# A body of its own for experts with 129 to 160 tokens in a two-layer transformer kernel

### Which function is being tuned?

```python
def swiglu(x, w_gate, w_up, w_down):
    return (jax.nn.silu(x @ w_gate) * (x @ w_up)) @ w_down

def moe_swiglu(x, w_router, w_gate, w_up, w_down):
    logits = (h @ w_router).astype(jnp.float32)
    top_logit, top_e = lax.top_k(logits, TOP_K)
    top_w = jax.nn.softmax(top_logit, axis=-1)
    ...
    # each expert: swiglu of the tokens routed to it, weighted by top_w and added up
```

### Which lines change?

The bound between the third and the fourth kind of expert moves from 192 to 160 tokens. An expert of the third kind keeps its first 128 tokens in three passes. Its further tokens, up to 32, are no longer split: their operands (`xq`, `htq`) are 4-byte values with 32 columns, and the products read the weights from the landing ring (`raw`) and not from the split parts. Four such products, each for another 128 rows of the contraction, go to four column groups of 32; the four partial sums are then added up by copies of ScalarE and additions of VectorE (`fold_first`, `fold_second`, `fold`); those of the down products are added by the combining matmul, for which the selection matrix is written four times (`shifted`). An expert of 161 to 192 tokens would now take two full tiles. Counters that engines wait on count to 6 and 4 a block instead of 4 and 2 (`MSG`, `OK`).

```diff
-KINDS = ((True,), (False,), (False, True), (False, False))
-KIND_LIMITS = (HALF, P, P + HALF)
+QUARTER = P // 4
+SMALL, ONE, MIXED, TWO = range(4)
+KIND_LIMITS = (HALF, P, P + QUARTER)
...
+            def fold_first(e, b, u, p):
+
+                act.wait_ge(unit_used, unit_no(e, b, p) + 1)
+                a.activation(ge[0:HALF, u, 1, :], ps[HALF:P, 6 + u, :], ACT.Copy).then_inc(msg_done, 1)
+
+            def fold_second(e, b, u):
+
+                act.wait_ge(mh_ok, OK * (MOE_BLOCKS * e + b) + 2 - u)
+                a.activation(y_part(0, u)[0:QUARTER], ge[QUARTER:HALF, u, 1, :], ACT.Copy).then_inc(msg_done, 1)
+
+            def mixed_silu(e, b):
+
+                a.activation(ge[:, 0, 0, :], ps[:, 4, :], ACT.Silu)
+                act.wait_ge(mh_ok, OK * (MOE_BLOCKS * e + b) + 3)
+                a.activation(ge[0:QUARTER, 0, 1, :], ge[0:QUARTER, 0, 1, :], ACT.Silu).then_inc(msg_done, 1)
...
                 with act.Fori(1, MOE_BLOCKS) as b:
                     moe_hi(e, b, 2)
                     moe_hi(e, b, 3)
-                    if tiles[-1]:
-                        up_copy(e, b, nt - 1, 1)
+                    fold_first(e, b, 1, 1)
+                    fold_second(e, b, 1)
                     moe_hi(e, b, 4)
                     moe_hi(e, b, 5)
-                    silu(e, b, tiles, 3)
+                    fold_first(e, b, 0, 3)
+                    fold_second(e, b, 0)
+                    mixed_silu(e, b)
                     moe_hi(e, b + 1, 0)
                     moe_hi(e, b + 1, 1)
-                    hT(e, b, tiles)
+                    mixed_hT(e, b)
...
-            link(v.tensor_scalar(eq[:, 0, :], kind, 2.0, float(HALF), ALU.is_equal, ALU.mult))
-            for t in range(T):
-                link(v.tensor_tensor(pos2[:, t, :], pos[:, t, :], eq[:, 0, :], ALU.add))
+            for j in range(1, 4):
+                link(v.tensor_scalar(eq[:, 0, :], kind, float(MIXED), float(QUARTER * j), ALU.is_equal, ALU.mult))
+                for t in range(T):
+                    link(v.tensor_tensor(shifted[j][:, t, :], pos[:, t, :], eq[:, 0, :], ALU.add))
...
+            def fold(e, b, u):
+
+                n = MSG * (MOE_BLOCKS * e + b) + 3 - 2 * u
+                half, quarter = ge[0:HALF, u, 1, :], ge[0:QUARTER, u, 1, :]
+                dve.wait_ge(msg_done, n)
+                v.tensor_tensor(half, ps[0:HALF, 6 + u, :], half, ALU.add).then_inc(mh_ok, 1)
+                dve.wait_ge(msg_done, n + 1)
+                ins = v.tensor_tensor(quarter, y_part(0, u)[0:QUARTER], quarter, ALU.add)
+                if u == 0:
+                    ins.then_inc(mh_ok, 1)
...
+            def mixed_into(u, e, b, p, first=False):
+
+                for a in range(2):
+                    into_unit(u, e, b, p, a, 0, first)
+
+                    def quarter(half):
+                        w = raw[:, BLOCK_UNITS * half + p + a, :]
                         for cc in range(4):
...
+                            o = QUARTER * (4 * a + cc)
+                            last = t_.matmul(ps[QUARTER * cc:QUARTER * cc + QUARTER, 6 + u, :], xq[:, o:o + QUARTER],
+                                             w[:, 512 * cc:512 * cc + 512], start=a == 0, stop=a == 1)
+                        last.then_inc(unit_used, 1)
+
+                    by_half(e, b, quarter)
+
+            def mixed_down(e, b, p, stop=False):
+
                 for a in range(2):
...
+                    down_unit(e, b, p, a, 1, stop)
+
+                    def quarter(half):
+                        w = raw[:, BLOCK_UNITS * half + p + a, :]
+                        for cc in range(2):
+                            o = QUARTER * (2 * a + cc)
                             for q in range(2):
...
+                                at_ = QUARTER * (2 * q + cc)
+                                last = t_.matmul(ps[at_:at_ + QUARTER, 2 + q, :], htq[:, o:o + QUARTER],
+                                                 w[:, cc * D + q * 512:cc * D + q * 512 + 512], start=False, stop=False)
...
+            def mixed(e, before, after):
+
+                mixed_into(1, e, 0, 2, True)
+                mixed_into(0, e, 0, 4)
+                combine(e, before, 2)
...
+                with pe.Fori(1, MOE_BLOCKS) as b:
+                    pe.wait_ge(pt_sb, e + 1)
+                    mixed_into(1, e, b, 0)
+                    pe.wait_ge(mhl_done, MOE_BLOCKS * e + b)
+                    mixed_into(0, e, b, 2)
+                    mixed_down(e, b, 4)
+                    h_transpose(e, b, 2)
```

More of the change, by code:

```diff
@@ L32 @@
 HALF = P // 2
-KINDS = ((True,), (False,), (False, True), (False, False))
-KIND_LIMITS = (HALF, P, P + HALF)
-NONE = len(KINDS)
+QUARTER = P // 4
+SMALL, ONE, MIXED, TWO = range(4)
+KIND_LIMITS = (HALF, P, P + QUARTER)
+NONE = TWO + 1
+MSG, OK = 6, 4
 EPS = 1e-6
@@ L197, in program @@
         lg, eq, mk1, mk2, io8, mm, pos2, mr, pos, cnt = (small8(i) for i in range(10))
+        shifted = (pos, pos2, small8(14), small8(15))
+        xq = area[:, 6400:6400 + KC * QUARTER]
+        htq = rt[:, 256:256 + 4 * QUARTER]
         def x_tile(part, i, c):
@@ L802, in gather_hi, with gather_quarter @@
                 return ins
+            def gather_quarter(e):
+                for c in range(KC):
+                    bank, o = gather_at(1, c)
+                    a.activation(xq[:, QUARTER * c:QUARTER * c + QUARTER], ps[:, bank, o:o + QUARTER], ACT.Copy,
+                                 scale=vec[:, V_FFN + KC + c:V_FFN + KC + c + 1])
             def enter(e, kind):
@@ L808, in enter @@
                 gather_hi(e, 0, range(4)).then_inc(xgh_done, 1)
-                with act.If(kind >= 2):
+                with act.If(kind == MIXED):
+                    act.wait_ge(gath_ps, 2 * e + 2)
+                    gather_quarter(e)
+                with act.If(kind == TWO):
                     act.wait_ge(gath_ps, 2 * e + 2)
@@ L867, in small, with silu, hT, large @@
                 gate_copy(e, b, 0, 3)
-                silu_sum(e, b, 0, 2)
+                silu_sum(e, b, 0, MSG - 2)
                 small_tail(e, b)
[L871 to L886, removed]
-                act.wait_ge(mhT_ps, MOE_BLOCKS * e + b + 1)
[L888 to L892, removed]
+            def silu(e, b, nt, p):
+                act.wait_ge(unit_used, unit_no(e, b, p) + 1)
+                for i in range(nt):
+                    ins = a.activation(ge[:, 0, i, :], ps[:, 4 + 2 * i, :], ACT.Silu)
+                ins.then_inc(msg_done, MSG - 1)
+            def hT(e, b, nt):
+                act.wait_ge(mhT_ps, MOE_BLOCKS * e + b + 1)
+                for i in range(nt):
+                    ins = a.activation(ht[:, 0, 512 * i:512 * i + 512], ps[:, tr_bank(i, nt), :], ACT.Copy)
                 ins.then_inc(msg_done, 1)
-            def large(e, before, tiles):
-                nt = len(tiles)
+            def large(e, before, nt):
                 moe_hi(e, 0, 5)
@@ L901, in large, with mixed_hT, mixed @@
                     act.wait_ge(comb_ps[3], e)
-                if tiles[-1]:
-                    up_copy(e, 0, nt - 1, 3)
                 moe_hi(e, 1, 0)
-                silu(e, 0, tiles, 5)
+                silu(e, 0, nt, 5)
                 moe_hi(e, 1, 1)
-                hT(e, 0, tiles)
+                hT(e, 0, nt)
                 pt_copy(e, nt)
+                with act.Fori(1, MOE_BLOCKS) as b:
+                    for p in range(2, BLOCK_UNITS):
+                        moe_hi(e, b, p)
+                    silu(e, b, nt, 3)
+                    moe_hi(e, b + 1, 0)
+                    moe_hi(e, b + 1, 1)
+                    hT(e, b, nt)
+            def fold_first(e, b, u, p):
+                act.wait_ge(unit_used, unit_no(e, b, p) + 1)
+                a.activation(ge[0:HALF, u, 1, :], ps[HALF:P, 6 + u, :], ACT.Copy).then_inc(msg_done, 1)
[6 more added lines that the diff above has]
+                a.activation(ge[0:QUARTER, 0, 1, :], ge[0:QUARTER, 0, 1, :], ACT.Silu).then_inc(msg_done, 1)
+            def mixed_hT(e, b):
+                act.wait_ge(mhT_ps, MOE_BLOCKS * e + b + 1)
+                a.activation(htq.rearrange("p (c n) -> p c n", c=4),
+                             ps[:, tr_bank(1, 2), :].rearrange("p (c n) -> p c n", c=4)[:, :, 0:QUARTER], ACT.Copy)
+                a.activation(ht[:, 0, 0:512], ps[:, tr_bank(0, 2), :], ACT.Copy).then_inc(msg_done, 1)
+            def mixed(e, before):
+                moe_hi(e, 0, 5)
+                y_out(e, before)
+                act.wait_ge(comb_ps[3], e)
+                fold_first(e, 0, 1, 3)
+                fold_second(e, 0, 1)
+                moe_hi(e, 1, 0)
+                fold_first(e, 0, 0, 5)
+                fold_second(e, 0, 0)
+                mixed_silu(e, 0)
+                moe_hi(e, 1, 1)
+                mixed_hT(e, 0)
+                pt_copy(e, 2)
                 with act.Fori(1, MOE_BLOCKS) as b:
@@ L925, in _ @@
                 enter(e, kind)
[L926 to L932, removed]
```

(219 more changed lines are left out.)

32 lines of the change are left out of this document (15 added, 17 removed).

### What does the profiler show before the change?

The page is one execution under the profiler, slowest core; times in us unless marked ns, Lnnn a source line. Parts: engine busy times, 40 slices in busy tenths (PEclk is TensorE's granted clock), DMA queues, the critical chain, the costliest instruction groups (busy, mean ns, idle before and its releaser), DMA issues.

```text
span 1575.1 us, 21441 instructions
## 1 busy us (share of the span) xinstructions
PE 1406.4 (89%) x6747; PEld 1026.6 (65%) x6748; DVE 1060.3 (67%) x994; ACT 855.3 (54%) x871; POOL 175.8 (11%) x148
## 2 busy tenths in 40 slices
PE   5987899999998788789999888889999999888886
PEld 5976778888777445567777444445788788544442
DVE  4897554445574675366665676776988888776775
ACT  4334444434533565344554666666677677766663
POOL 0690000000000300020000300300400400300000
PEclk9986899999999899989999999999999999999999
DMA  9731145555407499736665899999999899899993
GB/s 321 237 108 54 28 147 187 187 186 186 135 27 294 167 396 394 271 118 220 222 224 197 297 389 395 394 394 395 394 384 336 320 371 373 316 390 394 394 394 137
DMA packets 200605, 424.15 MB, mean 269 GB/s; under 512 B 9887, under 2 KB 46963, under 8 KB 200563
## 3 DMA queue, kind: packets, MB, share of 16 engines
q1 hardware_dynamic: 195732, 419.57, 73.9%
q10 hardware_dynamic: 4830, 4.00, 0.8%
HBM read 422.49 MB, written 1.05 MB: 269 GB/s over the span
## 4 chain that ended last, share of the span: by engine, by line
PE 66%; DVE 17%; ACT 8%; issue 4%; DMA 2%; ACTq 1%; DVEq 1%; POOL 0%; SPq 0%; POOLq 0%
PE ps L1499 14%; PE ps L1500 14%; PE ps L1501 14%; PE ps L1942 8%; PE ps L1943 7%; DVE w_lo L958 7%; ACT w_hi L548 4%; DVE raw L1026 2%; PE ps L1900 2%; DMA raw<-in_moe_w_up 2%; PE ps L2002 2%; PE ps L1988 1%; ACT raw L836 1%; PE ps L1945 1%; PE ps L1944 1%
## 5 line engine op out<-in xcount | busy, mean ns | idle before, releaser
L958 DVE TENSOR_TENSOR w_lo<-raw,w_hi 128x2048 fp32r<-128x2048 f32 x266 | 600.9, 2286 | 160.5 <-ACT w_hi L548 160.3
L548 ACT ACTIVATE w_hi<-raw 128x2048 fp32r x266 | 505.9, 1914 | 133.8 <-PE ps L1943 78.3
L1942 PE MATMUL ps<-w_hi,ra 128*128 128x512 f32 x588 | 245.3, 417 | 82.3 <-DVE w_lo L958 73.7
L1499 PE MATMUL ps<-w_hi,ra 128*128 128x512 f32 (+2 forms) x704 | 274.9, 390 | 12.9 <-issue 5.8
L1500 PE MATMUL ps<-w_lo,ra 128*128 128x512 f32 (+2 forms) x704 | 269.2, 382 | 0.0
L1501 PE MATMUL ps<-w_hi,ra 128*128 128x512 f32 (+2 forms) x704 | 269.0, 382 | 0.0
L1943 PE MATMUL ps<-w_lo,ra 128*64 128x512 f32 x588 | 232.6, 396 | 0.0
L1942 PEld LDWEIGHTS ps<-w_hi,ra 128*128 128x128 f32 x588 | 111.1, 189 | 185.3 <-DVE w_lo L958 135.9
L952 DVE TENSOR_TENSOR w_lo<-raw,w_hi 128x2048 fp32r<-128x2048 f32 x62 | 142.8, 2307 | 93.4 <-ACT w_hi L543 93.4
L1499 PEld LDWEIGHTS ps<-w_hi,ra 128*128 128x128 f32 (+1 forms) x704 | 131.1, 186 | 45.8 <-issue 8.2
L543 ACT ACTIVATE w_hi<-raw 128x2048 fp32r<-128x2048 f32 x62 | 118.5, 1917 | 73.4 <-PE ps L1501 68.5
(11 more groups left out here) (267 smaller groups left out, 1609.6 us busy)
## 6 DMA issues: line engine op xcount, KB each, us to landing
raw<-in_moe_w_up SPq DMA_DIRECT2D x112, 1024.0 KB, 8.8
raw<-in_moe_w_gate SPq DMA_DIRECT2D x112, 1024.0 KB, 8.6
raw<-in_moe_w_down SPq DMA_DIRECT2D x112, 1024.0 KB, 9.8
raw<-in_ffn_w_gate SPq DMA_DIRECT2D x22, 512.0 KB, 3.9
raw<-in_ffn_w_up SPq DMA_DIRECT2D x22, 512.0 KB, 4.8
raw<-in_ffn_w_down SPq DMA_DIRECT2D x11, 1024.0 KB, 4.9
raw<-in_nsa_conv_w_in SPq DMA_DIRECT2D x9, 1024.0 KB, 11.9
raw<-in_gmlp_w_in SPq DMA_DIRECT2D x8, 1024.0 KB, 5.1
```

What stands on the lines that cost most here:

```text
L548: a.activation(w_hi[:, p % PARTS, :], moe_raw(e, p, b), ACT.Copy).then_inc(hi_done, n)
L958: v.tensor_tensor(w_lo[:, p % PARTS, :], moe_raw(e, p, b), w_hi[:, p % PARTS, :].bitcast(F32), ALU.subtract).then_inc(lo_done, n)
L1499: t_.matmul(dst, lh, rh, start=start, stop=False)
L1942: t_.matmul(dst, both, rh, start=start, stop=False)
```

### What were the times without the change?

| | value |
|---|---|
| median of three runs | 1576.76 us |
| the profiled execution, own time | 1576.98 us |
| its span | 1575.1 us |
| TensorE matmul (PE) busy | 1406.4 us (89%) |
| VectorE (DVE) busy | 1060.3 us (67%) |
| ScalarE (ACT) busy | 855.3 us (54%) |
| mean granted TensorE clock | 0.968 |
| moved from memory | 422.49 MB, 269 GB/s over the span |

### What was expected?

TensorE was taken to bound the changed expert: blocks of 28.4 - 10.9 + 5.5 = 23.0 us, plus 1 to 2, so 24.5 us, saving 28 us over seven blocks. 1577 - 29 gave 1548 us, range 1534 to 1563 us.

### Faster or slower?

The edit hardly moved the run time (-0.46%).

The changed kernel takes 1569.67 us (median of 20 runs), the kernel before 1576.43 us (20 runs): the ratio is 0.9954, with a 95% interval of 0.9943 to 0.9965. That is faster by 7 us, where 28 us were forecast. One of the 20 runs of the changed kernel, 1650.35 us at a granted clock of 0.83, is a slow one and not in the ratio. The span of the profiled execution falls by 6.8 us, from 1575.1 to 1568.3 us.

A forecast was written before the change was run, and what follows sets the result against it.

The forecast's parts named there:

- TensorE bounds the expert, and a block goes from 28.4 to about 24.5 us: In the expert with a full and a packed tile, TensorE sets the pace; each of seven blocks saves 4 us.
- Four plain products, on four groups of 32 columns, run at once: In the changed expert's blocks, 24 plain products run as six sets of four, 5.5 us a block.
- the 0.91 us assumed: Time for one set of plain products, taken from two running at once on two column groups before the change.
- The additions of the partial sums cost 1 to 2 us a block, with the branches and switches of column groups: In the changed expert, hand-overs between engines, six branches and column-group switches add 1 to 2 us to each block.
- the ideal 23.0 us: A changed block without overheads: 28.4 us, less 10.9 for 48 packed passes, plus 5.5 for 24 plain products.
- The entry loses some VectorE work, and the longer routing chain adds about 1 us: On entering the changed expert VectorE has less work, no size given; the routing chain costs about 1 us more.
- The forecast gain of 29 us: Whole kernel: 1577 us falls by 29 us to 1548 us, 28 us of it from the seven blocks.
- The expert may have more than 160 tokens, and then take two tiles: Strongest rival: changed expert takes 144 passes a block, about 38 us more over seven blocks, 1615 us; no separate chance given.
- What it saves should reach the end almost whole: After the changed expert, later experts go at the pace of memory, which waits for free slots, so the saving remains.
- The size of the saving: Over the changed expert's seven blocks, 4 us each, 28 us in all.

### Why was the prediction wrong?

The main cause: what the new body saves is partly spent again at the switches into and out of the changed expert, where TensorE waits for its own instructions. These waits grew from 5.82 to 11.87 us and from 2.95 to 12.01 us, 15.1 us together, because the change also moved the body to another place in TensorE's program. The operands of the products behind these waits were there 11.7 and 16.3 us earlier, and the DMA queue that carries instructions moved three packets in each of the two waits, where it moved one in each before. With the new body put back in the old place, and nothing else altered, the kernel took 1556.12 us instead of 1569.67; with the old body moved to the new place, the kernel before took 1587.23 us instead of 1576.43.

- *TensorE bounds the expert, and a block goes from 28.4 to about 24.5 us.* Right: 24.51 us, with TensorE busy throughout such a block. (Only the expert's first block holds a long idle spell, 10.6 us ahead of its transposes; before there were two, of 5.74 and 5.14 us.) From the first product of the expert to the end of its last one the time falls from 224.3 us (642.36 to 866.64) to 196.7 us (650.27 to 846.93), by 27.6 us, where 28 us were forecast.
- *Four plain products, on four groups of 32 columns, run at once.* Right within a tenth: four take 0.99 us against the 0.91 us assumed.
- *The additions of the partial sums cost 1 to 2 us a block, with the branches and switches of column groups.* The sum fits, 24.51 against the ideal 23.0 us. The six sets of four plain products make 0.5 us of this; how the rest splits was not measured.
- *The entry loses some VectorE work, and the longer routing chain adds about 1 us.* The forecast gain of 29 us is 28 us for the blocks and 1 us less for the chain, so it counts about 2 us for the entry without writing them down. The work is indeed less: the operands are there 0.2 us after TensorE's last product (638.40 to 638.58 us), where it was 2.35 us. But TensorE starts only 11.7 us later, so nothing of it arrives. The routing chain on VectorE grew from 8.51 to 10.47 us, by 2.0 us and not 1.
- *The expert may have more than 160 tokens, and then take two tiles.* It does not: the mixed body runs.
- *What it saves should reach the end almost whole.* This is the step that failed. The sum took the waits of TensorE at the two ends of the expert to cost what they cost before. Of the 27.6 us, 7.9 us are gone at the first product (6.05 us of them in the wait on entering, the rest ahead of it) and 9.1 us in the wait on leaving; 10.6 us are left at the next expert's first product (869.59 against 858.95 us) and 6.8 us at the end.
- *The rest.* The last 3.8 us go after that. The expert right behind takes 104.21 us instead of 102.12 us from its first product to its first gathering product, and its first products ran at the lower clock. Each of the three later small experts takes about 0.6 us more, the two with one full tile the same as before. A block of a small expert, whose work did not change, takes 14.56 us (from 900.84 to 915.40 us) against 14.46 us (909.82 to 924.28 us); why is not shown.
- *The size of the saving.* Even in the old place the new body brought 20.4 us and not 28. In the profiled execution of that kernel 28.1 us are there at the next expert's first product (841.45 against 869.59 us) and 25.1 us at the end. That execution took 1552.37 us, 3.8 us less than the median of its four, so how much of the gap of 7.6 us is scatter and how much is lost for good stays open.

The sign was there to be read: the change reorders the branches of TensorE's program, and in the kernel before TensorE's waits at both switches already ended in "issue", which means that the profile shows nothing that the engine waited for, with one instruction packet in each. The Trainium skill, "Runtime: NRT & Kernel Launch", section "Instruction fetch mechanics", says that instructions are refilled in blocks of 16 KiB and that a taken branch to a target outside the resident blocks stalls until the block is fetched. The trace agrees: the packets are of 16,384 bytes, and three such fetches stand in each 12 us wait. The same section of the Trainium skill tells of a window of two blocks. Here the switch at 1080.84 us, which takes the same jump back of some 2,850 instructions from the loop's end to its head, has no packet and an idle time of 0.66 us, so the measurement shows that more stays resident than that.

### What carries over to other kernels?

In a kernel with run-time branches, the place of a body can be part of its cost. Here a body right behind the loop's head was entered after a wait of 5.8 us instead of 11.9 us, and leaving out a body that the inputs don't reach, between the running one and the loop's end, took away the wait of 12 us on leaving. Which order is best in another program has to be measured. Read an idle spell that ends in "issue" beside the packets of the instruction queue in the same window before calling it unexplained. When a change reorders branches, cost the switches as well as the loop.

### What did the runs show of the hardware?

The long wait on leaving the changed expert costs more than its own length. TensorE's granted clock over this wait and the first products behind it (846.93 to 862.39 us) is 0.67, and full from there on:

```profile
846.93:862.39 15.46, 3.45 (x9) 2.31 (x9) 2.29 (x1) 1.91 (x1) 0.00 (x0) 0.67 0.26 80
862.39:866.00 3.61, 3.61 (x17) 2.38 (x15) 1.26 (x1) 3.32 (x5) 0.00 (x0) 1.00 0.51 153
```

The timeline shows the same at the products, which start 0.43 us apart after the wait and 0.24 us apart a little later; that is the lower (1.2 GHz) and the higher (2.4 GHz) of the two levels:

```profile
859.54 0.63 PE L2022 MATMUL ps<-w_lo,ra 128*64 128x512 f32 x1
859.96 0.63 PE L2021 MATMUL ps<-w_hi,ra 128*128 128x512 f32 x1
...
862.62 0.40 PE L2022 MATMUL ps<-w_lo,ra 128*64 128x512 f32 x1
862.86 0.39 PE L2021 MATMUL ps<-w_hi,ra 128*128 128x512 f32 x1
```

With the unused body left out there is no wait on leaving, and the granted clock stays at 1.00 from 838 to 845 us.

Over the whole execution the instruction queue moved 29 packets in the kernel before and 35 in the changed one: six more packets of 16 KB, 0.1 MB in some 424 MB. Five of the six lie in the two waits or just ahead of them, beside 15 us of idle time.
